# GLA heads reordered, and the convolution's weight tiles issued from GpSimd's queue, in a two-block decoder on eight cores

**Trace summary.** One profiled execution on the slowest core, in us unless ns is written; L12 is line 12 of the kernel. 1 busy time (PEld: TensorE's weight loads), 2 busy tenths in 40 slices (PEclk: granted clock), 3 DMA queues, 4 the chain that ended last, 5 costly groups with the idle time before them and its releaser, 6 DMA issues.

```text
span 858.8 us, 14131 instructions; the slowest of 8 cores (850.1 to 858.8 us)
## 1 busy us (share of the span) xinstructions
PE 821.1 (96%) x5492; PEld 702.4 (82%) x5492; DVE 558.9 (65%) x1012; ACT 441.0 (51%) x838; POOL 10.5 (1%) x18
## 2 busy tenths in 40 slices
PE   5999999999999999999999999679999999999996
PEld 5877878989889899999999987478999999953332
DVE  5647547559657698998888775269888877530001
ACT  6753324547645466644666544257666665431220
POOL 1100200000000000000000000000000000000000
PEclk9999999969999999999999999889999999999999
DMA  8808601515565156766676476508998777799994
GB/s 267 266 27 192 138 25 55 176 56 172 188 195 173 49 173 194 201 238 202 215 217 204 140 206 172 173 25 253 328 339 307 237 242 230 229 327 340 318 342 171
DMA packets 53330, 171.85 MB, mean 200 GB/s; under 512 B 6880, under 2 KB 12976, under 8 KB 53264
## 3 DMA queue, kind: packets, MB, share of 16 engines
q1 hardware_dynamic: 52208, 167.59, 61.7%
q0 software_dynamic: 1056, 3.36, 2.4%
HBM read 168.29 MB, written 2.64 MB: 199 GB/s over the span
## 4 chain that ended last, share of the span: by engine, by line
PE 78%; DMA 7%; DVE 7%; ACT 3%; issue 3%; SPq 1%; DVEq 0%; ACTq 0%
PE ps L760 29%; PE ps L762 13%; PE ps L868 7%; PE ps L752 3%; DMA glu_rows<-glu 3%; PE ps L828 3%; PE ps L829 3%; PE ps L830 3%; PE ps L754 3%; PE ps L753 3%; DMA raw_more<-in_weights 2%; DMA raw<-in_weights 2%; DVE w_lo L2031 1%; PE ps L1066 1%; PE ps L935 1%
## 5 line engine op out<-in xcount | busy, mean ns | idle before, releaser
L2031 DVE TENSOR_TENSOR w_lo<-raw,w_hi 128x1024 fp32r<-128x1024 f32 x177 | 214.3, 1219 | 16.1 <-ACT w_hi L1507 15.8
L1507 ACT ACTIVATE w_hi<-raw 128x1024 fp32r<-128x1024 f32 x177 | 184.3, 1049 | 55.2 <-PE ps L830 31.4
L760 PE MATMUL ps<-h_x,w_hi 128*128 128x444 f32 (+1 forms) x624 | 196.2, 377 | 5.5 <-DVE h_x L2585 4.7
L762 PE MATMUL ps<-h_x,w_lo 128*128 128x222 f32 (+1 forms) x624 | 164.1, 263 | 0.0
L760 PE MATMUL ps<-a_x,w_hi 128*128 128x444 f32 x448 | 142.6, 379 | 0.6 <-DVE a_x L2064 0.6
L760 PEld LDWEIGHTS ps<-h_x,w_hi 128*128 128x128 f32 x624 | 119.8, 192 | 13.2 <-issue 5.2
L762 PEld LDWEIGHTS ps<-h_x,w_lo 128*128 128x128 f32 x624 | 121.9, 195 | 0.0
L762 PE MATMUL ps<-a_x,w_lo 128*128 128x222 f32 x448 | 118.0, 263 | 0.0
L760 PE MATMUL ps<-mid_x,w_hi 128*128 128x384 f32 x352 | 100.9, 360 | 1.6 <-DVE mid_x L2064 1.4
L760 PEld LDWEIGHTS ps<-a_x,w_hi 128*128 128x128 f32 x448 | 84.3, 188 | 8.3 <-issue 1.2
L762 PE MATMUL ps<-mid_x,w_lo 128*128 128x192 f32 x352 | 88.1, 250 | 0.0
(11 more groups left out here) (319 smaller groups left out, 1196.5 us busy)
## 6 DMA issues: line engine op xcount, KB each, us to landing
raw<-in_weights SPq DMA_DIRECT2D x195, 512.0 KB, 4.4
raw_more<-in_weights SPq DMA_DIRECT2D x52, 512.0 KB, 8.9
raw_last<-in_weights SPq DMA_DIRECT2D x30, 512.0 KB, 15.6
raw_token<-in_weights SPq DMA_DIRECT2D x20, 512.0 KB, 17.4
raw_hidden<-in_weights SPq DMA_DIRECT2D x8, 512.0 KB, 11.2
rep<-glu_rows SPq DMA_DIRECT2D x28, 99.5 KB, 2.5
band_bias<-bias_rows POOLq DMA_DIRECT2D x1, 1536.0 KB, 18.5
h_past<-in_x_past SPq DMA_DIRECT2D x2, 580.0 KB, 12.2
```

The source lines that it names most:

```text
L760: mm(ps[:, o % 4, 0:2 * n].rearrange("p (a n) -> p a n", a=2), w_hi[:, t % RING, s], both(k), start=first, stop=False, skip_group_check=True)
L762: return mm(ps[:, o % 4, 0:n], w_lo[:, t % RING, s], x_hi[:, k, c0:c0 + n], start=False, stop=last, skip_group_check=True)
L1507: A_(w_hi[:, u % RING, :], raw_tile(u), ACT.Copy).then_inc(w_hi_ready, 1)
L2031: V.tensor_tensor(w_lo[:, u % RING, :], raw_tile(u), f32(w_hi[:, u % RING, :]), ALU.subtract)\
```

**Starting point.**

- profiled execution: 860.66 us
- its span, slowest core (core 0): 858.8 us (all cores 850.1 to 858.8)
- TensorE busy (PE): 821.1 us, 96%
- VectorE / ScalarE / GpSimd busy: 558.9 / 441.0 / 10.5 us
- mean granted clock of TensorE, core 0: 0.978
- chain that ended last: PE 78%, DMA 7%, VectorE 7%, ScalarE 3%, issue 3%
- `glu_rows` writes on that chain: 3% of the span
- weight tile in the raw ring, SyncE's queue: 512 KB, 4.4 us from issue to landing (median)
- `band_bias` write, GpSimd's queue: 1536 KB, 18.5 us from issue to landing

**Computes.**

```python
def gla_chunked(q, k, v, g_log):            # per head, chunks of 64
    A = jnp.where(tril, q_dec @ k_dec.T, 0.0)
    o = A @ v + q_dec @ s_prev              # s_prev: scanned state of the chunks before
    ...
gla_o = rms_norm(gla_o, gla_out_norm_g)     # per head of 128
gla_out = gla_o * jax.nn.silu(gr)
return jnp.concatenate([fox_out, gla_out], axis=-1) @ w_out

def conformer_conv(x, w_pw1, b_pw1, w_dw, b_dw, ln_g, ln_b, w_pw2, b_pw2):
    a = jax.nn.glu(x @ w_pw1 + b_pw1, axis=-1)
    y = conv_general_dilated(a, w_dw, causal, width 31, one filter a channel) + b_dw
    return jax.nn.silu(layernorm(y, ln_g, ln_b)) @ w_pw2 + b_pw2
```

**Modification.** The 18 tiles from the seventh of `conv_in` to the last of `conv_out` are issued by GpSimd, each behind the same low part as before, on semaphores of their own; SyncE's loop keeps only the writes and reads of gated values. In the GLA part TensorE does head 0's output and head 2's scores ahead of the fourth gate product, and all four `gla_stat` ahead of the second tile's share of mixing; ScalarE squares head 0 before the fourth gate and the table load; the work of ScalarE and VectorE on the heads is written out in a new order.

```diff
--- before.py
+++ after.py
@@ -158,7 +158,9 @@
     BEFORE[_t] = _last.get(raw_slot(_t))
     _last[raw_slot(_t)] = _t
 
-NTH = {_t: sum(raw_slot(_u) == raw_slot(_t) for _u in range(_t + 1)) for _t in range(TILE0["end"])}
+POOL_TILES = range(TILE0["conv_in"] + RAW_RING, LATE)
+NTH = {_t: sum(raw_slot(_u) == raw_slot(_t) and (_u in POOL_TILES) == (_t in POOL_TILES) for _u in range(_t + 1))
+       for _t in range(TILE0["end"])}
 
 
 HID0 = {"hidden0": 0, "hidden1": 16, "ffn_hidden0": 32}
@@ -584,6 +586,7 @@
         bias_masked = sem("bias_masked")
         y_out = sem("y_out")
         raw_in = [sem(f"raw_in{i}") for i in range(TOKEN_RING)]
+        pool_raw_in = [sem(f"pool_raw_in{i}") for i in range(RAW_RING)]
         w_hi_ready = sem("w_hi_ready")
         w_lo_ready = sem("w_lo_ready")
         tile_used = sem("tile_used")
@@ -712,8 +715,7 @@
             sp.dma_start(mem_f[:], A["mem_f"].rearrange("(c p) n -> p c n", p=P)).then_inc(mem_in, 16)
             load_tiles(TILE0["mix_out"] + 2, TILE0["mem_k"])
             sp.dma_start(vec[:, small:], A["vectors"][:, small:]).then_inc(taps_in, 16)
-            at = TILE0["conv_in"] + 10
-            load_tiles(TILE0["mem_k"], at)
+            load_tiles(TILE0["mem_k"], POOL_TILES[0])
             for m in range(KC - 1):
 
                 sp.wait_ge(glu_ready, m + 1)
@@ -726,8 +728,7 @@
                     sp.dma_start(rep[QUAD * s:QUAD * (s + 1), m % 2, :, 0:REP],
                                  bass.AP(glu_dram.tensor, m * P * GLU_ROW + FIRST_TAP + TAPS_A_SHIFT * s,
                                          [[GLU_ROW, QUAD], [QUAD * GLU_ROW, SHIFTS], [1, REP]])).then_inc(rep_in[m % 2], 16)
-                load_tiles(at + 2 * m, at + 2 * m + 2)
-            load_tiles(at + 2 * (KC - 1), TILE0["end"])
+            load_tiles(LATE, TILE0["end"])
             y_f = out.rearrange("(c p) n -> p c n", p=P)
             for half in range(2):
                 sp.wait_ge(final_scaled, (half + 1) * KC // 2)
@@ -1193,26 +1194,27 @@
             gla_ds(1)
             gla_r(2)
             pe.wait_ge(states_ready, 1)
+            gla_o(0)
+            gla_a(2)
             gla_r(3)
             mix = output_blocks("mix_out", h_hi, h_lo, (0, WIN), ready=OP0["gla"] - 4, both=second_both(WIN))
             fox_chunks = range(FOX_W // P)
-            gla_o(0)
-            gla_a(2)
             gla_o(1)
             gla_a(3)
 
+            pe.wait_ge(states_ready, 2)
+            gla_stat(0)
+
             pe.wait_ge(acc_read, OUT0["mix_out"])
-            pe.wait_ge(states_ready, 2)
             mix(0, fox_chunks)
-            gla_stat(0)
-            gla_o(2)
 
             pe.wait_ge(a_masked, 4)
             gla_stat(1)
+            gla_o(2)
             gla_o(3)
-            mix(1, fox_chunks)
             gla_stat(2)
             gla_stat(3)
+            mix(1, fox_chunks)
             for k in range(FOX_W // P, KC - 1):
                 for j in range(2):
                     mix(j, [k])
@@ -1501,7 +1503,7 @@
                 while hi_made[0] <= min(t, TOKEN - 1):
                     u = hi_made[0]
                     hi_made[0] += 1
-                    act.wait_ge(raw_in[raw_slot(u)], 16 * NTH[u])
+                    act.wait_ge((pool_raw_in if u in POOL_TILES else raw_in)[raw_slot(u)], 16 * NTH[u])
                     if u >= RING:
                         act.wait_ge(tile_used, u - RING + 1)
                     A_(w_hi[:, u % RING, :], raw_tile(u), ACT.Copy).then_inc(w_hi_ready, 1)
@@ -1754,17 +1756,21 @@
                 act.wait_ge(acc_read, OUT0["gla_r"] + hd + 1)
                 A_(gr[:, hd, :], gr[:, hd, :], ACT.Silu).then_inc(silu_ready, 1)
 
+            def head_power(hd):
+                act.wait_ge(o_ready, hd + 1)
+                if hd >= 2:
+
+                    act.wait_ge(head_stat, 8 + hd - 1)
+                head_square(8 + hd, ps[:, GLA_O_BANK[hd], 0:WIN])
+
             for hd in range(GLA_HEADS):
                 gate(hd)
                 if hd < 3:
                     splits("gla_r", hd + 1, hd + 2)
+                if hd == 2:
+                    head_power(0)
             exp_and_ln()
...
 
             def head_hi(hd):
                 act.wait_ge(head_done, 8 + hd + 1)
@@ -1776,15 +1782,22 @@
                 for c in range(first, end):
                     A_(m_hi[:, c, :], mem_f[:, c, :], ACT.Copy, scale=v_("norm_mem_g", c)).then_inc(mem_hi, 1)
 
-            for t in range(GLA_HEADS + 2):
-                if t < GLA_HEADS:
-                    head_power(t)
-                if t == 3:
-                    memory_hi(0, KC // 2)
-                if 1 <= t <= GLA_HEADS:
-                    norm(8 + t - 1, WIN, bank=GLA_STAT_BANK[(t - 1) % 2])
-                if t >= 2:
-                    head_hi(t - 2)
+            def head_norm(hd):
+                norm(8 + hd, WIN, bank=GLA_STAT_BANK[hd % 2])
+
+            head_power(1)
+            head_norm(0)
+            memory_hi(0, 2)
+            head_norm(1)
+            head_hi(0)
+            head_power(2)
+            head_hi(1)
+            head_power(3)
+            head_norm(2)
+            head_norm(3)
+            head_hi(2)
+            head_hi(3)
+            memory_hi(2, KC // 2)
 
             split_hi(TILE0["mix_out"] + HI_AHEAD)
             split_hi(TILE0["mix_out"] + HI_AHEAD + 1)
@@ -2012,6 +2025,10 @@
                                     ALU.add).then_inc(bias_masked, 1)
             pool.wait_ge(gate_b_in, 16 * 3)
             nc.gpsimd.tensor_copy(bias[:, :, MID], sinks[:]).then_inc(bias_masked, 1)
+
+            for t in POOL_TILES:
+                pool.wait_ge(w_lo_ready, BEFORE[t] + 1)
+                dma(raw_tile(t), A["weights"][t]).then_inc(pool_raw_in[raw_slot(t)], 16)
 
 
         @block.vector
@@ -2409,10 +2426,8 @@
             states(1)
             gate_values(2)
             split_lo(TILE0["gla_r"] + 2 + AHEAD)
+            mask(2)
             gate_values(3)
-            split_lo(TILE0["gla_r"] + 3 + AHEAD)
-            mask(2)
-            mask(3)
 
             def head_gated(hd):
 
@@ -2438,17 +2453,23 @@
                 for c in range(first, end):
                     chunk_lo(m_lo[:, c, :], m_hi[:, c, :], mem_f[:, c, :], v_("norm_mem_g", c), c, mem_hi, mem_lo)
 
-            for t in range(GLA_HEADS + 2):
-                if t < GLA_HEADS:
-                    head_gated(t)
-                if t == 3:
-                    memory_lo(0, KC // 2)
-                if t == 1:
-                    split_lo(TILE0["mix_out"] + AHEAD)
-                if 1 <= t <= GLA_HEADS:
-                    head_scaled(t - 1)
-                if t >= 2:
-                    head_lo(t - 2)
+            head_gated(0)
+            mask(3)
+            head_gated(1)
+            split_lo(TILE0["gla_r"] + 3 + AHEAD)
+            head_scaled(0)
+            memory_lo(0, 2)
+            head_scaled(1)
+            head_lo(0)
+            head_lo(1)
+            split_lo(TILE0["mix_out"] + AHEAD)
+            head_gated(2)
+            head_gated(3)
+            head_scaled(2)
+            head_scaled(3)
+            head_lo(2)
+            head_lo(3)
+            memory_lo(2, KC // 2)
             split_lo(TILE0["mix_out"] + AHEAD + 1)
```

More of the change, by code:

```diff
@@ L1755, in gate @@
                 A_(gr[:, hd, :], gr[:, hd, :], ACT.Silu).then_inc(silu_ready, 1)
[L1757 to L1761, removed]
             def head_power(hd):
@@ L1767, in head_power @@
                 head_square(8 + hd, ps[:, GLA_O_BANK[hd], 0:WIN])
+            for hd in range(GLA_HEADS):
+                gate(hd)
+                if hd < 3:
+                    splits("gla_r", hd + 1, hd + 2)
+                if hd == 2:
+                    head_power(0)
+            exp_and_ln()
             def head_hi(hd):
```

**Estimate beforehand.** The prediction took TensorE as the bound, with two small holes. From 861.1 us it subtracted 8.3 (row waits), 1.3 (clock) and 0.5 (GLA) to get 851.0 us, range 845.5 to 857.0 in 8 cases of 10.

**After the run.** Faster: a run takes 1.3% less time than it did.

| | before | after |
|---|---|---|
| median of the runs | 859.64 us (857.88 to 861.31, 4 runs) | 849.35 us (848.71 to 850.48, 4 runs) |
| profiled execution | 860.66 us | 848.71 us |
| spans of the cores | 850.1 to 858.8 us | 838.5 to 846.9 us |
| mean granted clock, by core | 0.976 to 0.990 | 0.988 to 0.994 |

The ratio is 0.9873, 95% interval [0.9845, 0.9901]: about 10.9 us. The span that core 0 had, 858.8 us, is 845.0 us after; the slowest core after is core 2. Left out of every median and ratio here are executions in which the cores of one die show a lower granted clock than the others and the time is some per cent longer.

What follows compares the result with a forecast made beforehand.

Steps and rivals of the forecast that it cites:

- The whole 8.3 us of waits for the shifted rows go.: Convolution: TensorE's two waits for late shifted rows, 8.3 us in all, were to vanish entirely.
- The write stands behind 1 MB of weights; without it a round takes 1.7 + 1.8 = 3.5 us.: SyncE's queue in the convolution: without tiles, rounds of about 3.5 us, shorter than TensorE needs for a chunk.
- Half of 2.7 us from the clock after the idle stretch.: Convolution, 540 to 560 us: full clock would shorten busy time by 2.7 us; half, 1.3 us, was counted.
- The GLA part has only 0.8 us of idle TensorE; 0.5 us counted, and the clock may shift either way.: GLA part: new order puts work over 0.8 us of TensorE's waiting for heads' normalised values; 0.5 us counted, clock shift unsized.
- Nothing is given back.: Later stages: they stream weights only after the convolution's tiles are used, so they move forward with it, losing 0 us.
- The slow delivery: Rival, convolution tiles: GpSimd's queue takes 6.2 us a tile against SyncE's 4.4, giving 872 us; chance of slower 0.04.

**Why the prediction was right in the total and wrong in its parts.**

The change made the kernel 1.3% faster (ratio 0.9873, from 859.64 to 849.35 us). The forecast was 851.0 us in a range of 845.5 to 857.0. The main causes are two. In the convolution TensorE no longer waits for rows that come late: the stretch from the first tap matmul to the last mean of squares fell from 58.9 to 51.6 us, mean of the cores. In the GLA part TensorE is no longer held at 1.2 GHz for up to 17 us: from its first scores to the first scores of cross-attention it needs 112.2 us instead of 117.2.

- **"The whole 8.3 us of waits for the shifted rows go."** Nearly. On the core that was slowest before they fell from 8.3 to 2.3 us, on the mean core from 6.9 to 1.8. About 1 us of what is left is new: the first tap now waits for its rows, because tiles of GpSimd's queue move beside the first write and its reads: the four reads have landed 7.5 to 8.6 us after the first is issued, where it was 3.6 to 4.5. That is the 1.1 us given back ahead of the taps.

- **"The write stands behind 1 MB of weights; without it a round takes 1.7 + 1.8 = 3.5 us."** This step failed. The second to sixth write of the slowest core still landed after 4.9 to 6.6 us. A round took 7.1 us there ((526.59 - 483.93) / 6) where the slowest core of before had 7.6 ((535.68 - 489.99) / 6); means of the cores are 7.2 and 7.9. The 1.7 us belonged to the first write of the old kernel, which had the DMA engines to itself, not just its queue. The single packets show both in one queue before (sixth write of core 0): the 796-byte reads of the round before, then the tiles' 4096-byte packets, then the write. After, the packets of the two queues start between each other, and about 1 MB passes during an early write as it did before. The Trainium skill, page "DMA: Bandwidth & Descriptors", section "Issuing engines are not separate DMA queues", says that transfers of all issuing engines run on the same 16 DMA engines and interleave; the trace agrees (0.4 to 1.4 MB of tiles during each of the first five writes).

- **What did shorten the convolution.** With all of the change kept and two tiny copies a round put back on SyncE's queue, so that of the 1.0 us between the reads of a round and the next write 0.67 to 0.95 us were there again, the kernel took 847.86 us and the stretch 51.1 us. So the issue time is not the reason. The Trainium skill, page "DMA: Bandwidth & Descriptors", section "Issuing engines are not separate DMA queues", says that issuing from several engines only saves the time to issue; by that rule the gain would be that 1.0 us a round, and here the measurement decides. Nor is it the write's own queue: with the writes moved to GpSimd as well it took 847.86 us, too. What remains is when the tiles move. They had been tied to the rounds, two a round, the last two behind the last reads; they now go out as slots come free, the last at 523.14 us where the old kernel issued it at about 543. The last two rounds carry 0.1 to 0.7 and 0 to 0.4 MB beside the write instead of 1.0 each, the last write lands after 2.2 to 4.5 us instead of 4.9 to 5.9, it starts 31.5 to 33.9 us after the first tap instead of 35.4 to 39.8, and the rows keep up with TensorE. This last step is argued from the traces; no run isolates it, for instance by keeping the tiles on SyncE's queue but issuing them earlier.

- **"Half of 2.7 us from the clock after the idle stretch."** Of the right kind. Between 525 and 575 us the cores ran at half clock for 12.4 us in the mean before and for 5.5 us after. An estimate of its worth: behind the first tap, TensorE's waits for the rows fell from 6.9 to 0.9 us on the mean core, which leaves 1.3 of the 7.3 us to the clock and all else, as much as was counted. No run measures it alone.

- **"The GLA part has only 0.8 us of idle TensorE; 0.5 us counted, and the clock may shift either way."** This is the term that was mis-sized. The idle time was nearly the right size: on the one core that kept the full clock before, the part got 0.9 us shorter (112.6 to 111.7 us), and with the means of squares put back behind mixing it was 1.2 us longer. The rest is clock. Before, five of eight cores ran 13.7 to 17.1 us of the stretch from about 170 us on at half clock, while TensorE was busy without a gap. After, none ran more than 3.4 us so. With the heads reordered and all tiles left on SyncE's queue the kernel gained 0.5% (interval 0.2 to 0.8%), about 4.3 us instead of 0.5. In ten of twelve timed runs of the old kernel the slowest core had a mean granted clock of 0.973 to 0.978; in the ten with the heads reordered no core was under 0.981. What TensorE did around the fall: four groups of small matmuls, two outputs and two score products, one after the other from 168.5 to 173.1 us on core 0, whose clock fell at 172.15. With the dense fourth gate product between the first two groups and the last two, the clock fell on none of 40 cores (five profiles, one execution each) between 150 and 176 us. With the first two put behind it again and all else kept, it fell on six of eight cores at 170.1 to 174.0 us, for 3.4 to 6.8 us. Why it fell for a shorter time than before isn't settled, and that kernel's time (852.34 us) is not told from the whole change's by its interval. The new order has a fall of its own: for 3.4 us on three of eight cores, right behind the outputs of heads 2 and 3, which it puts in one piece; with a mean between them and mixing right behind them it fell on no core. The busy share hid the loss in the old kernel, as 20.00 of 20.00 us at a clock of 0.57 looks like a full engine. The Trainium skill, page "TensorE: Matmul & The Clock Gate", section "Why this matters for your kernels", ties drops in mid-kernel to idle gaps between bursts of matmuls. In this case's traces the drop at 170 us comes without such a gap: on core 2 PE is busy for 20.00 of the 20.00 us from 170 us on. By that rule nothing would have dropped here; the measurement decides.

- **"Nothing is given back."** 1.1 us were, ahead of the taps: from the first cross-attention scores to the first tap matmul the cores need 226.2 to 226.3 us before and 226.4 to 227.9 after. Behind the convolution the mean is 0.6 us longer, which is less than the spread over the cores.

The two errors had opposite signs: the convolution gave 6.2 us net (7.3 - 1.1) where 9.6 were counted, GLA 5.0 where 0.5 were counted. The total of 10.1 us came out close to the 10.3 us measured between the medians for that reason, which is luck.

**What to carry to other kernels.**

Multiply a stretch's busy share by its granted clock, core by core, before calling an engine full: a run of small matmuls can cost several us in clock with no idle time to show for it, and a dense product moved between its parts took most of it back here. Where one queue alternates between a latency chain and a bulk stream, let the stream follow its own slots on another queue; what was gained here, as far as the traces tell, is that the stream got ahead and left the last rounds alone, not a faster transfer beside it. A short transfer's time taken from a moment with idle DMA engines is no price for the same transfer in traffic.

**What the runs showed of the hardware.**

- The granted clock fell to one half with TensorE busy 100% of the time, and not on every core: in the old GLA order 17.1 us on one core, none on the next, with the same program. With only the convolution's tiles moved and the old GLA order, four cores had it (17.1, 3.4, 3.4, 3.4 us), against seven in the profile of before.
- Issuing a 512 KB tile took GpSimd 0.53 to 0.58 us and SyncE about 0.45 us (0.9 us for two). The tiles landed in a median of 5.7 us from GpSimd's queue and 5.1 us from SyncE's in that part of the kernel. The slow delivery that a 1536 KB write of 18.5 us had suggested did not come.
- A write of 112 KB took 1.7 us to its reads with idle DMA engines, 4.0 to 6.8 us with 1 MB of tiles under way in the same queue, and 4.8 to 7.0 us with about as much (0.6 to 1.4 MB, second to fifth write) in another queue.
